# The order of the query blocks in the last attention of a four-layer kernel: from block 3 down to 0, or from 0 up to 3

### What is the reference?

```python
def block(s0):
    tpos = s0 + jnp.arange(QB)
    sc = jnp.einsum('bghqd,bgjd->bghqj', qb, kcmp) + head_bias(rel_c)
    pc = masked_softmax(sc, rel_c >= 0) * (tpos >= CMP_BLOCK - 1).astype(jnp.float32)[:, None]
    oc = jnp.einsum('bghqj,bgjd->bghqd', pc, vcmp)
...
    ss = jnp.einsum('bghqd,bgqkd->bghqk', qb, kg) + bias_s
    ps = masked_softmax(ss, (rel_s >= 0)[:, :, None])
    osel = jnp.einsum('bghqk,bgqkd->bghqd', ps, vg)
...
    sw = jnp.einsum('bghqd,bgkd->bghqk', qb, kwb) + head_bias(rel_w)
    pw = masked_softmax(sw, mask_w)
    ow = jnp.einsum('bghqk,bgkd->bghqd', pw, vwb)
    return gb[:, 0, ..., None] * oc + gb[:, 1, ..., None] * osel + gb[:, 2, ..., None] * ow
```

### What does the change do?

The outer loop over the query blocks runs from 0 to 3 instead of from 3 to 0. So the list of units begins with the narrowest (7 and 128 keys) and ends with the widest (31 and 512 keys). The units themselves and everything else are as they were.

```diff
--- before.py
+++ after.py
@@ -2796,7 +2796,7 @@
 
 
     units = []
-    for i in reversed(range(TT)):
+    for i in range(TT):
         q = slice(i * P, (i + 1) * P)
         w = P * (i + 1)
         for h in range(NSA_H):
```

### What does the profiler show before the change?

How to read it: one execution, slowest core, us unless ns; L and a number is a source line. 1 busy time by engine, 2 the same in 40 slices (tenths; PEclk the granted TensorE clock), 3 DMA queues, 4 the chain that set the end, 5 groups by cost and what they waited for, 6 DMA issues and landing times.

```text
span 3280.6 us, 36185 instructions
## 1 busy us (share of the span) xinstructions
PE 3132.5 (95%) x14236; PEld 2499.6 (76%) x14236; DVE 1370.3 (42%) x2455; ACT 1168.4 (36%) x2028; POOL 1148.8 (35%) x480
## 2 busy tenths in 40 slices
PE   8999998989999999999979999989999998989998
PEld 6888777658888878887848888867748877866786
DVE  5311396744121361112874221275344342156542
ACT  3222474333222342223414232343322341355522
POOL 4444431004444444444404444433414322300143
PEclk9999999699999999999989999999999999999999
DMA  4333221003233233333203323232312324300032
GB/s 142 97 97 97 81 90 39 1 20 99 95 102 96 86 95 97 96 96 106 90 20 115 97 97 97 90 109 91 104 32 96 97 87 170 106 21 1 22 96 76
DMA packets 76523, 274.33 MB, mean 84 GB/s; under 512 B 8471, under 2 KB 9367, under 8 KB 75972
## 3 DMA queue, kind: packets, MB, share of 16 engines
q1 hardware_dynamic: 76356, 272.03, 25.7%
HBM read 269.85 MB, written 2.15 MB: 83 GB/s over the span
## 4 chain that ended last, share of the span: by engine, by line
PE 84%; DVE 11%; ACT 2%; issue 2%; POOL 1%; DMA 0%; SPq 0%; ACTq 0%; DVEq 0%; POOLq 0%
PE ps L480 23%; PE ps L482 23%; PE ps L481 23%; PE ps L1479 4%; PE ps L1453 3%; DVE arena L2101 3%; PE ps L1467 2%; DVE arena L1735 1%; PE ps L1465 1%; PE ps L2671 1%; PE ps L2533 1%; DVE arena L1500 0%; POOL w_lo L455 0%; ACT w_hi L432 0%; PE ps L2484 0%
## 5 line engine op out<-in xcount | busy, mean ns | idle before, releaser
L455 POOL TENSOR_TENSOR w_lo<-ring,w_hi 128x1024 fp32r<-128x1024 f32 x463 | 1133.0, 2449 | 2106.8 <-ACT w_hi L432 2065.6
L480 PE MATMUL ps<-x_hi,w_hi 128*128 128x512 f32 x2168 | 860.2, 397 | 34.3 <-POOL w_lo L455 21.2
L482 PE MATMUL ps<-x_hi,w_lo 128*128 128x512 f32 x2168 | 849.0, 392 | 0.0
L481 PE MATMUL ps<-x_lo,w_hi 128*128 128x512 f32 x2168 | 848.9, 392 | 0.0
L432 ACT CAST w_hi<-ring 128x1024 fp32r<-128x1024 f32 x473 | 493.9, 1046 | 745.4 <-PE ps L482 737.0
L480 PEld LDWEIGHTS ps<-x_hi,w_hi 128*128 128x128 f32 x2168 | 410.5, 189 | 128.1 <-issue 19.9
L481 PEld LDWEIGHTS ps<-x_lo,w_hi 128*128 128x128 f32 x2168 | 410.6, 189 | 88.7 <-issue 4.4
L482 PEld LDWEIGHTS ps<-x_hi,w_lo 128*128 128x128 f32 x2168 | 410.1, 189 | 86.7
L480 PE MATMUL ps<-r_hi,w_hi 128*128 128x512 f32 x1120 | 437.6, 391 | 11.5 <-issue 11.5
L481 PE MATMUL ps<-r_lo,w_hi 128*128 128x512 f32 x1120 | 437.0, 390 | 0.0
L482 PE MATMUL ps<-r_hi,w_lo 128*128 128x512 f32 x1120 | 436.8, 390 | 0.0
(11 more groups left out here) (240 smaller groups left out, 3296.1 us busy)
## 6 DMA issues: line engine op xcount, KB each, us to landing
ring<-in_stream SPq DMA_DIRECT2D x473, 512.0 KB, 3.5
arena<-in_cmp_w SPq DMA_DIRECT2D x16, 512.0 KB, 4.5
arena<-frev SPq DMA_DIRECT2D x1, 3072.0 KB, 14.5
h<-in_x SPq DMA_DIRECT2D x4, 512.0 KB, 6.9
out<-arena SPq DMA_DIRECT2D x4, 512.0 KB
arena<-in_p SPq DMA_DIRECT2D x2, 512.0 KB
arena<-in_mem SPq DMA_DIRECT2D x1, 1024.0 KB
arena<-in_pool_recip SPq DMA_DIRECT2D x1, 1024.0 KB
```

The costliest lines, as they stand in the source:

```text
L455: self.nc.gpsimd.tensor_tensor(self.w_lo[:, n % SPLIT, :], self.ring[:, n % RING, :], self.w_hi[:, n % SPLIT, :].bitcast(F32), ALU.subtrac ...
L480: nc.tensor.matmul(out, a[0], b[0], start=start, stop=False)
L481: nc.tensor.matmul(out, a[0], b[1], start=False, stop=False)
L482: return nc.tensor.matmul(out, a[1], b[0], start=False, stop=stop)
```

### What were the times without the change?

| | before |
|---|---|
| median of 3 runs | 3283.79 us (3282.0 to 3283.79) |
| profiled execution | 3282.0 us, span 3280.6 us |
| TensorE busy | 3132.5 us (95%) |
| VectorE busy | 1370.3 us (42%) |
| ScalarE busy | 1168.4 us (36%) |
| GpSimd busy | 1148.8 us (35%) |
| chain that ended last | PE 84%, DVE 11%, ACT 2%, issue 2%, POOL 1% |
| mean granted TensorE clock | 0.976 |

### What was predicted before the run?

TensorE was taken to bound the attention stage. About -0.8 us at the start, +0.5 at the end and joints below 1 us either way gave -0.3 us on 3283.79: 3283 us, range 3279.5 to 3287.

### Did it help?

Change in run time: +0.57%.

With the blocks in the order 0 to 3 the kernel took 3303.01 us in the median of 4 runs (3300.85 to 3303.3), against 3283.79 us before: ratio 1.0057, 95% interval 1.004 to 1.0075. It is slower by 19 us, and outside the predicted range. The profiled execution took 3297.97 us, the quickest of the five on record, with a span of 3296.6 us, 16.0 us above that of before. One execution of the kernel before, timed later beside two variants, took 6028.94 us at a mean granted clock of 0.911; it enters no ratio here.

A forecast was written before the change was run, and what follows sets the result against it.

The forecast's parts named there:

- TensorE sets the pace: In this attention stage TensorE is busy 33.26 of 36.19 us with 512 keys, 20.37 of 21.0 us with 128.
- The steady part of each block costs the same wherever it stands: Each query block keeps its 36 units, widths and head order, so only two edges and three joints move.
- The edges: Start and end of the attention: about -0.8 us at the start and +0.5 us at the end.
- the start: Attention's first units: about -0.8 us, from shorter bias operations on VectorE, though with less score work to fill the wait.
- The first transposition: At the attention's start, up to 0.8 us earlier, as 128-wide bias operations are each about 0.4 us shorter.
- The end: Chain drains with wide operations: TensorE waits up to 1 us more, partly covered by longer products; +0.5 us in the sum.
- ascending joints: The three joints between query blocks: below 1 us either way.
- The clock: Narrow start behind an idle wait might lower TensorE's granted clock, losing 6.3 us, about 3290 us; slower given 0.05.
- an earlier stretch: From 2715 to 2730 us, granted clock 0.50 then 0.62; on a busy engine this would lose 2.5 + 3.8 us.
- the narrow block runs at a granted 1.00 now: Evidence set against a clock loss: the 128-key block has the full granted clock in the kernel before.

### Why was the prediction wrong?

The main cause: with the narrowest block first, TensorE's granted clock fell to 0.50 (1.2 GHz) 3 us after the attention's first scores, and the narrow heads did not bring it back. It stayed low for 55 us. A narrow head took 3.95 us instead of 2.72 us, and from the third narrow head to the third head of the next block it took 50.20 instead of 34.18 us; these 16.0 us are most of the 18.6 us by which the attention grew (211.05 to 229.6 us in the profiled executions). TensorE's idle time in it was 15.1 us before and 15.0 us after: the whole growth is the same matmuls taking longer. The kernel went from 3283.79 to 3303.01 us in the median.

The steps of the forecast, one by one:

- "TensorE sets the pace" was right, and it is the reason why the clock's fall reaches the end of the kernel undiluted.
- "The steady part of each block costs the same wherever it stands" failed. It holds at one clock only. In the kernel before, the narrow block ran last, behind a dense one, at a granted 1.00 and 2.72 us a head; moved to the start it ran at 0.50 and 3.95 us a head.
- The edges are small, as forecast, but the start has the wrong sign in the sum. The first transposition was to come up to 0.8 us earlier and came 0.72 us earlier (3.97 to 3.25 us behind the first score). This is no gain for the engine that sets the pace: it had 1.06 us of scores to run in that time where it had 2.35 us before, so its idle time there grew from 1.62 to 2.18 us. The end was forecast to wait up to 1 us and waits 0.61 us at its last visible place. With the blocks in the order 3, 0, 1, 2 the attention took 211.2 us at full clock against 211.05 us, so ascending joints and a 384-wide end are indeed worth nothing.
- The clock was named as the way to the slower side, through the right mechanism, at 6.3 us and with a chance of 0.05. The term was left out of the sum, and its size was wrong: the attention lost 18.6 us. The price came from an earlier stretch, of weight products without a gap, where the clock came back after 14 us; how long a low stretch lasts hangs on the work that runs in it. With only four narrow heads ahead of the wide blocks it lasted 14 us, with all twelve 55 us, and with the same twelve heads but two of their three scores computed 512 wide 10 us. The trace before had a nearer case, another attention of the kernel, where TensorE was busy for 50.00 of 50.00 us at 0.50 (601 to 651 us). The changed kernel's five executions all show the same mean clock, 0.967 or 0.968 (0.976 in the profiled execution before); one of them is traced.
- The evidence set against the clock, that "the narrow block runs at a granted 1.00 now", was read one step too far. It shows that narrow heads can keep a full clock, not that they can regain one. One head of the 512-wide block ahead of the narrow ones settles it: the clock fell for 3 us, the wide head brought it back, and the very same narrow heads then ran at 1.00 for 33 us; the kernel took 3285.89 us.

What starts the fall is only partly settled. All five executions with the two waits of 1.92 and 2.18 us and 1.06 us of matmuls between them show it in their mean clock. With the waits filled by useless matmuls two of ten still had it by their mean clock, and in the traced one TensorE was busy for 3.55 of 3.70 us when the clock fell some 4 us into the narrow heads. So the fall is much rarer with the waits filled, be it for the missing waits or for the dense work in them, and narrow heads suffice at times without any wait. Which property of the narrow work holds the clock down is open as well: the width of two scores per head was enough to change it, but behind one wide head the clock came back during products of 128x128.

The block order 3, 0, 1, 2 shows executions with a lower mean clock too (four of ten, 3290 to 3295 us), for which there is no trace, and so do four of the 44 executions of the kernel before that were timed beside the variants and enter the ratios (3289.6 to 3291.6 us at 0.972). An unchanged stage can do this much: in the traces an earlier attention is at half clock for 41 to 61 us, and the last attention begins between 2875.7 and 2885.8 us (the variant with extra matmuls aside). For the kernel before, the 7.5 us between 2878.3 and 2885.8 would give about 3289.5 us by estimate; the slowest of the order 3, 0, 1, 2 are beyond that and stay open.

The Trainium skill, page TensorE: Matmul & The Clock Gate, Part 1, says of the gate that "the default state is throttled, and activity releases the throttle". The trace agrees on the two levels, 0.50 and 1.00 of 2.4 GHz. Taken as the busy share of the profile, that activity did not release it here: 42.80 busy us of 42.80 at 0.50. The same page warns that clock records can be unreliable; here the durations agree with them (the two records of one 7-row product took 0.79 us in the low stretch and 0.48 us at full clock), so the low clock is real.

### What carries over to other kernels?

When work is reordered on an engine that sets the pace, ask what clock each part inherits, and put dense matmuls, not the smallest ones, right behind a wait: one head of the 512-wide block, which takes 6 us, ahead of the twelve narrow ones was worth 17 us (3285.89 against 3303.01 us). Price a possible low clock by the thin work that would run in it, head by head, and not by how long the low stretches of dense stages last. Look for a stage of the same make in the trace at hand: here an earlier attention had already stood at half clock for some 50 us. A full busy bar at half clock looks like good use; read the granted clock beside it. The Trainium skill, page Perfetto Trace Analysis, Matmul Optimizations, asks for matmuls "back-to-back in batches"; the traces add that back-to-back narrow ones were not enough (53.45 busy us of 53.50 at 0.50 in the variant without waits).

### What did the hardware show that was not expected?

The same stream of narrow matmuls ran at either clock, depending on the clock it began with: 32.07 busy us of 33.00 at 1.00 behind one dense head, 42.80 of 42.80 at 0.50 without it. At half clock a narrow head takes 45% longer (1.23 us), not twice as long. Waits that vanish explain little of the difference, as TensorE waited for only 0.63 of 21 us in the narrow block before; the matmuls themselves do not double (the two records of one product go from 0.29 to 0.43 us, from 0.48 to 0.79 us or from 0.49 to 0.80 us). A low stretch in a stage that nobody touched lasted 41 to 61 us from one traced execution to the next. And the useless widening of two score products per head ended the low stretch after 10 us while costing almost as much as the stretch did: 3301.21 us against 3303.01 us.
